# Weight transfers of the expert stage: two pieces in one transfer, or each piece in its own

## The chip, the cores and the metric

The kernel runs on one core of a Trainium2 chip. The metric is the device time of one execution in microseconds (us). Data move between device memory and the core's on-chip memory by 16 DMA engines; the engines that compute are TensorE (PE), VectorE (DVE), ScalarE (ACT) and GpSimd (POOL). SyncE (SP) computes nothing here: it issues nearly all loads.

## What is computed

A trunk of two layers over 256 tokens of width 1024, in float32. Each layer has a mixer (stick-breaking attention, a state-space scan and a short convolution, gated and summed) and then a feed-forward part: dense in the first layer, eight experts in the second. The change touches only the loading of the experts' weights, which the reference uses so:

```python
D_MODEL, SEQ, FF_DIM, N_EXPERTS, TOP_K = 1024, 256, 3584, 8, 2

def swiglu(x, w_gate, w_up, w_down):
    return (jax.nn.silu(x @ w_gate) * (x @ w_up)) @ w_down

def moe_swiglu(xn, w_router, w_gate, w_up, w_down):
    logits = (xn @ w_router).astype(jnp.float32)
    top_vals, top_idx = lax.top_k(logits, TOP_K)
    ...
    for e in range(N_EXPERTS):
        out = out + combine[..., e:e + 1].astype(xn.dtype) * swiglu(xn, w_gate[e], w_up[e], w_down[e])
    return out
```

`w_gate[e]` and `w_up[e]` are 1024 x 3584, `w_down[e]` is 3584 x 1024: 14.7 MB each, 44 MB per expert, 352 MB for all eight.

## The kernel before, in words

The kernel runs the mixer of layer 0, its dense part, the mixer of layer 1, the routing, and then the experts one after the other. An expert's work is three blocks in a row, `g` (gate), `u` (up) and `d` (down); the kernel calls one expert an item. `BLOCKS` lists them, 24 in all.

The weights pass through one ring in on-chip memory, `moe_ring`, 128 partitions by 22 x 1792 words. It is filled in pieces called atoms. A unit of gate or up is one eighth of the matrix (128 rows of 3584 words, one row per partition) and has two atoms of 1792 words (`HW`), the left and the right half of its columns. A unit of down is four or two rows of 1024 words in every partition (`D_ROWS = [4, 4, 4, 2]`, for each of two halves of the matrix) and has as many atoms. So an item has 8 + 8 + 8 units. `PLACE` gives each atom its place in the ring: one after the other, back to word 0 when the next does not fit; an atom is never split.

`pieces_of(n, u)` (L155) says which atoms of a unit are moved by one transfer: it returns ranges of atoms. A range starts at atom 0, wherever the next place does not follow the last one, and at every atom while the ring is filled for the first time (`s < FIRST_TURN`, the first eleven units: gate and the first up units of item 0). `load_piece` issues one such range as one `dma_start` on SP, whose completion adds 16 to the semaphore `moe_full` of the unit. For item 0, whose expert is known beforehand, a unit's 128 rows are neighbours in memory; for the others partition p takes row 8p + u, so the rows of a unit lie eight rows apart, and down takes rows of 1024 words that lie together in a group of 14.

`load_block` (L677) issues a block unit by unit in the order of the ring. Ahead of a unit it waits until the units that had its places are used (`unit_used`, raised by PE after the last matmul of a unit). Before block `d` of item 0 and before each later expert SP also waits for, or reads, the list of experts. On PE, `unit(n, u, i)` waits until `moe_full` has counted all pieces of the unit (`full_at`, which counts with `pieces_of`); only then do its matmuls run. In `gate_or_up` (L1207) they take the left half and the right half of a unit in turn, in `down` (L1231) the rows two at a time. Items 1, 3, 5 and 7 have two groups of 32 token slots, the others three, so the latter have more matmuls for the same weights. A loop for further items, beyond the eighth, is issued the same way; it is entered only where an expert has too many tokens.

Of the kernel before, what the change touches and what calls it, by code (L numbers as in the profile page):

```python
# [7 lines left out]
def trunk_kernel(nc, x, gain_mix, w_in, lam_re, lam_im, log_dt, b_re, b_im, c_re, c_im, ssm_d, w_glu,  # L8
# [95 lines left out]
    BLOCKS = [(kind, i) for i in range(NE) for kind in ("g", "u", "d")]  # L104
# [5 lines left out]
    def atom_of(kind):  # L110
        return D if kind == "d" else HW
# [38 lines left out]
    FIRST_TURN = next(s for s in range(1, len(UNITS)) if 0 in PLACE[UNITS[s]])  # L150
# [4 lines left out]
    def pieces_of(n, u):  # L155

        s, places, size = SEQ[n, u], PLACE[n, u], atom_of(BLOCKS[n][0])
        starts = [a for a in range(len(places))
                  if a == 0 or s < FIRST_TURN or places[a] != places[a - 1] + size]
        return list(zip(starts, starts[1:] + [len(places)]))  # L160
    assert USED_AT[LOOP_AT] == UNROLLED * USED and SEQ[LOOP_AT, 0] == UNROLLED * ITEM_UNITS
    assert SEQ[LOOP_AT, 0] % MOE_SEMS == 0
# [5 lines left out]
    def full_at(n, u):  # L168
        s = SEQ[n, u]
        return sum(len(pieces_of(*UNITS[r])) for r in range(s % MOE_SEMS, s + 1, MOE_SEMS))  # L170

    def full_per_item(n, u):
        first = SEQ[LOOP_AT, 0] + SEQ[n, u] % MOE_SEMS
        return sum(len(pieces_of(*UNITS[r])) for r in range(first, first + ITEM_UNITS, MOE_SEMS))
# [103 lines left out]
    with ctx:  # L278
# [355 lines left out]
        def _(sp):  # L634
# [42 lines left out]
            def load_block(n, e, waited=0, shift=0, freed=freed_at):  # L677
                for u in range(units_in(BLOCKS[n][0])):
                    if SEQ[n, u] < FIRST_TURN:
                        continue  # L680
                    if freed(n, u) > waited:
                        waited = freed(n, u)
                        sp.wait_ge(unit_used, shift + waited)
                    for first, end in pieces_of(n, u):
                        if (SEQ[n, u], first) not in FIRST_ATOMS:
                            load_piece(n, u, first, end, e, BLOCKS[n][1] == 0)
                return waited
# [1564 lines left out]
```

## Time and profile before

| what | us |
|---|---|
| median of 3 runs | 1511.45 |
| lowest and highest run | 1510.21, 1514.07 |
| the profiled execution | 1509.94 |
| its span, from the first instruction to the last | 1508.1 |
| PE busy | 1449.3 (96%) |
| DVE, ACT, POOL busy | 602.8, 346.9, 219.3 |
| experts' loads with all DMA engines busy, from the windows | about 757 to 1490 |

The profile shows for each engine when it is busy, and for each idle stretch which event ended it. Matmuls are pipelined and their ends are modelled, so a PE that is shown as busy is not at its peak. A DMA transfer has a time of issue, when SP hands it over, and a landing, when its semaphore is complete; between them it stands in a queue or moves. The DMA share is the mean share of the 16 engines' time in which a packet was under way; packets that overlap on an engine count twice, so it can be a little over 1.

### The profile page before, as it was taken

Reading aid. Unit: us, or ns where it says so; the run is one execution under the profiler, and the core shown is the slowest. Engines: PE = TensorE matmul, PEld = TensorE weight load, DVE = VectorE, ACT = ScalarE, POOL = GpSimd, SP = SyncE. Lnnn points to the kernel's source line nnn. Section 1 sums busy time; section 2 is a strip of 40 time slices with the busy share of each in tenths; the row PEclk is TensorE's granted clock in tenths of the full one; section 3 lists DMA queues with packets and bytes.
Section 4 is the critical chain, followed back from the end, with each engine's and each line's share of the span. In section 5 each row is a group of like instructions: output and inputs, shape, how many; then the busy total and the mean of one; then the engine's idle time right before and its main releaser. Section 6 shows DMA issues by size and latency. Waiting matters only on the chain.

```text
span 1508.1 us, 29028 instructions
## 1 busy us (share of the span) xinstructions
PE 1449.3 (96%) x13015; PEld 898.4 (60%) x13015; DVE 602.8 (40%) x925; ACT 346.9 (23%) x426; POOL 219.3 (15%) x279
## 2 busy tenths in 40 slices
PE   7899999999999999999999999999899997999986
PEld 6898999999999989994333333333233332333321
DVE  5898777755556578654021210212003002102111
ACT  5543355444445453331100000000000000000001
POOL 3447379300000047200000000000000000000000
PEclk9999999999999999999999999999999999999998
DMA  9572474555564462598999999999999999999994
GB/s 264 179 218 96 126 252 163 201 188 176 188 197 144 136 217 84 196 402 351 370 412 423 425 426 425 425 426 425 426 426 425 426 427 424 425 425 426 426 424 200
DMA packets 127310, 468.08 MB, mean 310 GB/s; under 512 B 8400, under 2 KB 93392, under 8 KB 104016
## 3 DMA queue, kind: packets, MB, share of 16 engines
q1 hardware_dynamic: 124272, 464.54, 78.7%
q8 instruction: 104, 1.70, 0.5%
q0 software_dynamic: 416, 1.05, 0.3%
q10 hardware_dynamic: 2496, 0.61, 0.2%
q14 instruction: 22, 0.18, 0.0%
HBM read 461.98 MB, written 1.05 MB: 307 GB/s over the span
## 4 chain that ended last, share of the span: by engine, by line
PE 54%; DMA 12%; ACT 1%; DVE 1%; POOL 1%; issue 1%; DVEq 0%; SPq 0%; ACTq 0%; POOLq 0%
PE work L1207 13%; PE acc L1231 12%; PE work L813 11%; PE acc L1207 10%; DMA moe_ring<-in_moe_w_down 7%; DMA moe_ring<-in_moe_w_up 4%; PE ssm_y L1207 3%; PE acc L1156 1%; PE acc L1164 1%; PE acc L813 0%; POOL attn L2107 0%; PE work L840 0%; POOL rtmp L2195 0%; PE acc L904 0%; PE acc L1180 0%
## 5 line engine op out<-in xcount | busy, mean ns | idle before, releaser
L813 PE MATMUL work<-xs,parts 128*128 128x256 f32 x3600 | 452.7, 285 | 10.6 <-DVE parts L1579 5.4
L813 PEld LDWEIGHTS work<-xs,parts 128*128 128x128 f32 x3600 | 440.8, 190 | 15.9 <-issue 11.2
L1579 DVE TENSOR_TENSOR parts<-ring,parts 128x2048 fp32r<-128x2048 f32 x94 | 221.8, 2364 | 106.2 <-ACT parts L1307 105.9
L1207 PE MATMUL work<-moe_ring,arena 128*32 128x448 f32 x2560 | 263.6, 541 | 0.0
L1231 PE MATMUL acc<-moe_ring,arena 128*32 128x512 f32 x2240 | 246.2, 596 | 15.4 <-DMA moe_ring<-in_moe_w_down 15.3
L1207 PE MATMUL acc<-moe_ring,arena 128*32 128x448 f32 x2048 | 217.1, 542 | 12.6 <-DMA moe_ring<-in_moe_w_up 9.7
L1307 ACT ACTIVATE parts<-ring 128x2048 fp32r<-128x2048 f32 x94 | 179.2, 1910 | 85.3 <-PE work L813 61.8
L1231 PEld LDWEIGHTS acc<-moe_ring,arena 128*32 128x32 f32 x2240 | 72.4, 110 | 187.4 <-issue 163.9
L1207 PEld LDWEIGHTS work<-moe_ring,arena 128*32 128x32 f32 x2560 | 84.3, 111 | 157.8 <-issue 157.1
L1207 PEld LDWEIGHTS acc<-moe_ring,arena 128*32 128x32 f32 x2048 | 63.7, 110 | 142.2 <-issue 124.6
L2014 DVE STREAM_TRANSPOSE arena<-acc 128x768 f32<-128x768 f32 x7 | 6.9, 983 | 209.8 <-PE acc L1180 209.8
L813 PE MATMUL acc<-hs,parts 128*128 128x256 f32 x672 | 79.0, 277 | 1.3 <-DVE hs L1822 1.3
L813 PEld LDWEIGHTS acc<-hs,parts 128*128 128x128 f32 x672 | 77.7, 188 | 1.4 <-DVE parts L1579 1.4
L1516 ACT ACTIVATE arena<-acc 96x512 f32<-96x512 f32 x4 | 2.4, 592 | 295.5 <-PE acc L1231 295.5
L1500 ACT ACTIVATE arena<-acc 128x448 f32<-128x448 f32 x16 | 7.8, 542 | 248.9 <-PE ssm_y L1207 149.3
L2107 POOL TENSOR_SCALAR_AFFINE_SELECT attn<-attn 128x512 f32<-128x512 f32 x16 | 22.4, 1398 | 289.8 <-DVE attn L1724 269.0
L1984 DVE SCALAR_TENSOR_TENSOR arena<-acc,arena 128x512 f32<-128x512 f32 x28 | 21.0, 751 | 107.6 <-PE acc L1156 106.1
L1207 PE MATMUL ssm_y<-moe_ring,arena 128*32 128x448 f32 x512 | 60.0, 539 | 0.0
L1512 ACT ACTIVATE arena<-acc 64x256 f32<-64x256 f32 x4 | 1.5, 377 | 231.3 <-PE acc L1231 231.3
L2030 DVE TENSOR_TENSOR arena<-arena,acc 64x512 f32<-64x512 f32 x4 | 2.7, 679 | 123.2 <-ACT arena L1517 123.2
L2006 DVE TENSOR_TENSOR arena<-arena,acc 128x448 f32<-128x448 f32 x16 | 9.2, 618 | 92.0 <-PE ssm_y L1207 49.3
L1419 ACT ACTIVATE sig<-work 128x256 f32<-128x256 f32 x48 | 18.4, 383 | 107.8 <-PE work L813 107.8
(334 smaller groups left out, 1111.5 us busy)
## 6 DMA issues: line engine op xcount, KB each, us to landing
moe_ring<-in_moe_w_up SPq DMA_DIRECT2D x60, 1792.0 KB, 32.3
moe_ring<-in_moe_w_gate SPq DMA_DIRECT2D x56, 1792.0 KB, 29.9
moe_ring<-in_moe_w_down SPq DMA_DIRECT2D x43, 2048.0 KB, 31.6
ring<-in_w_in SPq DMA_DIRECT2D x44, 1024.0 KB, 7.0
moe_ring<-in_moe_w_down SPq DMA_DIRECT2D x18, 1024.0 KB, 33.1
ring<-in_dense_w_gate SPq DMA_DIRECT2D x14, 1024.0 KB, 5.1
ring<-in_dense_w_up SPq DMA_DIRECT2D x14, 1024.0 KB, 5.1
ring<-in_dense_w_down SPq DMA_DIRECT2D x14, 1024.0 KB, 5.0
```

Source lines behind the costliest of these rows:

```text
L813: last = nc.tensor.matmul(out_ap, a, b, start=start and n == 0, stop=stop and n == len(pairs) - 1, skip_group_check=shared)
L1156: nc.tensor.matmul(acc[:, half, :], sel[0:few, t * P:t * P + P], y_out[0:few, half * OUT_COLS:half * OUT_COLS + OUT_COLS], start=True, sto ...
L1164: nc.tensor.matmul(x_rows[GRP * q:GRP * q + GRP, g * XQ:g * XQ + XQ], picks[:, t, g * GRP:g * GRP + GRP], xn_tok[:, t, q * XQ:q * XQ + XQ] ...
L1207: last = nc.tensor.matmul(banks[g][GRP * q:GRP * q + GRP, 0:CHUNK], x, w[k][half][:, at_col:at_col + CHUNK], start=k == 0, stop=k == KT - ...
L1231: last = nc.tensor.matmul(acc[GRP * q:GRP * q + GRP, b, :], eh[:, half, D_FIRST[u] + f + kk, g * GRP:g * GRP + GRP], w[f + kk][:, col * OU ...
L1307: nc.scalar.activation(parts[:, s % PARTS, 0, :], ring[:, n % RING, :], ACT.Copy)\
L1419: nc.scalar.activation(sig[:, n % 2, :], bank[:, 0:L], ACT.Sigmoid).then_inc(sig_ready, 1)
L1500: nc.scalar.activation(erow[:, half, g, :], banks[g][:, 0:CHUNK], ACT.Silu).then_inc(silu_set, 1)
L1579: tt(parts[:, s % PARTS, 1, :], ring[:, n % RING, :], parts[:, s % PARTS, 0, :].bitcast(F32), ALU.subtract).then_inc(lo_ready, 1)
L1984: stt(h_tok[:, t, lo:lo + OUT_COLS], acc[:, half, :], own_share[:, t:t + 1], h_tok[:, t, lo:lo + OUT_COLS], ALU.mult, ALU.add).then_inc(ad ...
L2006: tt(erow[:, half, g, :], erow[:, half, g, :], banks[g][:, 0:CHUNK], ALU.mult).then_inc(erow_ready, 1)
L2107: last = nc.gpsimd.affine_select(out=blk, in_=blk, compare_op=ALU.is_gt, fill=0.0, base=0, pattern=[[0, HB], [1, P]], channel_multiplier=-1)
```

## The change

One line of `pieces_of` is changed and one added. The rule "a range starts at atom 0" becomes "a range starts at every atom of a gate or up unit, and at every second atom of a down unit". Everything else follows from that: each half of a gate or up unit is a transfer of its own, 128 x 1792 words instead of 128 x 3584, and a down unit of four rows is two transfers of 128 x 2048 words. `full_at` counts more pieces, so PE waits for a larger number, which is reached when the whole unit has landed, as before. `freed_at` does not depend on the pieces.

```diff
@@ -155,8 +155,9 @@
     def pieces_of(n, u):
 
         s, places, size = SEQ[n, u], PLACE[n, u], atom_of(BLOCKS[n][0])
+        together = 2 if BLOCKS[n][0] == "d" else 1
         starts = [a for a in range(len(places))
-                  if a == 0 or s < FIRST_TURN or places[a] != places[a - 1] + size]
+                  if a % together == 0 or s < FIRST_TURN or places[a] != places[a - 1] + size]
         return list(zip(starts, starts[1:] + [len(places)]))
```

On SP, the first block of down weights (`d` of item 0) stands so before; the sizes behind a transfer are partitions x words, and the ring wraps inside the sixth of the eight units:

```order
L758 ISA x2
L675 DMA moe_ring<-in_moe_w_down 128x4096 [waits unit_used] x3
L675 DMA moe_ring<-in_moe_w_down 128x2048
L675 DMA moe_ring<-in_moe_w_down 128x4096 [waits unit_used]
L675 DMA moe_ring<-in_moe_w_down 128x3072 [waits unit_used]
L675 DMA moe_ring<-in_moe_w_down 128x1024
L675 DMA moe_ring<-in_moe_w_down 128x4096 [waits unit_used]
L675 DMA moe_ring<-in_moe_w_down 128x2048
```

And the same block of SP in the changed kernel, whose lines are numbered one higher:

```order
L676 DMA moe_ring<-in_moe_w_down 128x2048 [waits unit_used]
L676 DMA moe_ring<-in_moe_w_down 128x2048
L676 DMA moe_ring<-in_moe_w_down 128x2048 [waits unit_used]
L676 DMA moe_ring<-in_moe_w_down 128x2048
L676 DMA moe_ring<-in_moe_w_down 128x2048 [waits unit_used]
L676 DMA moe_ring<-in_moe_w_down 128x2048 x2
L676 DMA moe_ring<-in_moe_w_down 128x2048 [waits unit_used]
L676 DMA moe_ring<-in_moe_w_down 128x2048
L676 DMA moe_ring<-in_moe_w_down 128x2048 [waits unit_used]
L676 DMA moe_ring<-in_moe_w_down 128x1024 x2
L676 DMA moe_ring<-in_moe_w_down 128x2048 [waits unit_used]
L676 DMA moe_ring<-in_moe_w_down 128x2048 x2
```

Nine transfers have become fifteen; the waits stand at the same units.

On SP, further on, where the up block of item 1 follows the reading of an expert's number and the down block begins (ISA is register work or a wait of SP's own), before:

```order
L760 TENSOR_LOAD items
L760 ISA x2
L675 DMA moe_ring<-in_moe_w_up 128x3584 [waits unit_used] x8
L675 DMA moe_ring<-in_moe_w_down 128x4096 [waits unit_used]
L675 ISA [waits unit_used]
L675 DMA moe_ring<-in_moe_w_down 128x4096
```

The end of that up block and the start of the down block in the changed kernel:

```order
L676 DMA moe_ring<-in_moe_w_up 128x1792 [waits unit_used]
L676 DMA moe_ring<-in_moe_w_up 128x1792
L676 DMA moe_ring<-in_moe_w_down 128x2048 [waits unit_used]
L676 ISA
L676 DMA moe_ring<-in_moe_w_down 128x2048
L676 ISA [waits unit_used]
L676 DMA moe_ring<-in_moe_w_down 128x2048
```

Each unit's wait stands ahead of its first piece, and the second piece follows without one.

## Rows read from the trace of the kernel before

**Rows 1.** The page's head, GB/s in 40 slices of the span, and the packets

```profile
span 1508.1 us, 29028 instructions
...
GB/s 264 179 218 96 126 252 163 201 188 176 188 197 144 136 217 84 196 402 351 370 412 423 425 426 425 425 426 425 426 426 425 426 427 424 425 425 426 426 424 200
DMA packets 127310, 468.08 MB, mean 310 GB/s; under 512 B 8400, under 2 KB 93392, under 8 KB 104016
```

**Rows 2.** Windows: stretch, length, busy time of each engine, clock, DMA share, GB/s

```profile
core 0: us, PE busy (x) PEld busy (x) DVE busy (x) ACT busy (x) POOL busy (x), PEclk, DMA share, GB/s
...
690.00:757.00 67.00, 67.00 (x734) 24.09 (x726) 8.88 (x37) 3.81 (x8) 0.00 (x0) 1.00 0.93 362
757.00:800.00 43.00, 43.00 (x416) 13.19 (x409) 11.45 (x19) 1.78 (x3) 0.00 (x0) 1.00 1.00 413
...
1000.00:1100.00 100.00, 94.70 (x928) 31.82 (x927) 15.48 (x30) 2.60 (x6) 0.00 (x0) 1.00 1.01 426
1100.00:1200.00 100.00, 100.00 (x1028) 33.22 (x1026) 14.74 (x27) 4.61 (x9) 0.00 (x0) 1.00 1.01 425
```

**Rows 3.** The chain that ended last, its end: start us, length us, what

```profile
1448.78 41.30 DMA moe_ring<-in_moe_w_down
1490.12 5.40 PE acc L1231 x48
```

**Rows 4.** PE's waits from 690 us on: us in total, times, longest

```profile
PE acc L1231 <- DMA moe_ring<-in_moe_w_down: 15.3, 12, 2.1
PE acc L1207 <- DMA moe_ring<-in_moe_w_up: 9.7, 8, 2.6
PE acc L1207 <- issue: 2.9, 2, 1.5
```

**Rows 5.** SP's waits over the span, same columns

```profile
SPq L675 <- PE work L1207: 454.1, 112, 9.2
...
SPq L675 <- PE acc L1231: 168.3, 48, 7.2
```

**Rows 6.** DMA issues over the span: count, KB each, median us to landing

```profile
moe_ring<-in_moe_w_up SPq DMA_DIRECT2D x60, 1792.0 KB, 32.3
moe_ring<-in_moe_w_gate SPq DMA_DIRECT2D x56, 1792.0 KB, 29.9
moe_ring<-in_moe_w_down SPq DMA_DIRECT2D x43, 2048.0 KB, 31.6
...
moe_ring<-in_moe_w_down SPq DMA_DIRECT2D x18, 1024.0 KB, 33.1
...
moe_ring<-in_moe_w_down SPq DMA_DIRECT2D x4, 1536.0 KB, 25.4
```

**Rows 7.** DMA from 654 to 674 us: packets by size; per queue packets, MB, share

```profile
DMA packets 1315, 8.39 MB, mean 419 GB/s; under 512 B 146, under 2 KB 146, under 8 KB 1314
...
q1 hardware_dynamic: 1314, 8.37, 101.2%
q8 instruction: 1, 0.02, 0.3%
```

**Rows 8.** DMA from 870 to 928 us, the same

```profile
DMA packets 1943, 24.72 MB, mean 426 GB/s; under 512 B 219, under 2 KB 219, under 8 KB 219
...
q1 hardware_dynamic: 1939, 24.66, 100.3%
q8 instruction: 4, 0.07, 0.5%
```

**Rows 9.** SP's issue of gate transfers: ns min/median/max, first and last start

```profile
L675 SPq DMA_DIRECT2D moe_ring<-in_moe_w_gate x72: 328/333/6988, 625.5 to 1395.8; - x72
```

**Rows 10.** SP's timeline, 690 to 760 us: start, length, what, count

```profile
690.11 18.37 SPq L675 DMA_DIRECT2D moe_ring<-in_moe_w_up  x5
717.17 32.40 SPq L675 DMA_DIRECT2D moe_ring<-in_moe_w_down  x9
```

**Rows 11.** Windows near the end of loading, columns as in rows 2

```profile
1480.00:1490.00 10.00, 7.28 (x64) 2.06 (x64) 0.00 (x0) 0.00 (x0) 0.00 (x0) 1.00 0.53 221
```

## The prediction

> **What bounds the kernel now.** I read the slices of the page first. From the 22nd of the 40 slices to the 39th the core's DMA moves 423 to 427 GB/s in every slice [rows 1]. That is the mixture-of-experts stage, whose weights are the largest part of the bytes. The windows say which resource is late there. Between 1000 and 1100 us PE is busy for 94.70 of 100 us, between 1100 and 1200 us for all of it, and in both the 16 DMA engines show a share of 1.01 [rows 2]. So PE sometimes has nothing to do and the DMA engines always have. From 757 us on no window shows them below 1.00 until the last loads run out; between 690 and 757 us they show 0.93 [rows 2].
>
> The chain of waits agrees at its end: the last long step is a down transfer, issued at 1448.78 us and taking 41.30 us until PE can start at 1490.12 [rows 3]. The waits of PE in this stage name only moe_ring transfers of any size: 15.3 us for down weights, 9.7 us for up weights [rows 4]. SP, which issues the transfers, waits 454.1 and 168.3 us for PE to give ring places back [rows 5], yet that is not the limit: an issued transfer lands a median 30 us and more later [rows 6], so several are queued whenever SP waits. After the last landing come only the last matmuls, the exit of expert 8 and the output, some 18 us, which the change leaves alone. One more thing bears on the end: in the last ten microseconds of loading the share is 0.53 while PE still waits for pieces [rows 11, 3], so some of the 16 engines finish before others and the last decides.
>
> So from 757 to about 1490 us the time is what the DMA engines need for a fixed number of bytes. Any extra engine time per byte moves the end one for one, and PE, with idle time, hides nothing.
>
> **What the change does, and how often.** No byte, no PE instruction and no wait moves. Transfers are cut: 60 up and 56 gate transfers of 1792 KB become two of 896 KB each, 43 down transfers of 2048 KB become two of 1024 KB, four of 1536 KB become a pair and a single; those of 1024 KB stay [rows 6]. That is 116 + 43 + 4 = 163 more transfers. A transfer is 128 partition rows, one packet per row, eight per engine, and 16 packets of a few bytes that raise the semaphore: the counts under 512 B in both stretches below are an eighth of the others [rows 7, 8]. So each engine gets 8 x 163 = 1304 more data packets and 163 more small ones.
>
> **The price of one cut.** The trace holds both sizes. Between 654 and 674 us only first-turn pieces of 896 KB flow, packets of 7168 B: 1314 - 146 = 1168 of them in 20 us, or 20 x 16 / 1168 = 274.0 ns of an engine's time each, everything included [rows 7]. Between 870 and 928 us only 1792 KB transfers flow, packets of 14336 B: 1939 - 219 = 1720 in 58 us, 539.5 ns each [rows 8]. Two small ones against a large one: 548.0 - 539.5 = 8.5 ns. The instruction fetches (q8) take 0.3% of the first stretch and 0.5% of the second; without them the two are 273.2 and 536.8 ns, a difference of 9.5 ns. Eight pairs make **0.076 us per cut transfer**. The bounds: 8.5 ns gives 0.068 us; counting busy time in place of elapsed time (101.2% and 100.3% of the engines [rows 7, 8], thus 277.3 and 541.1 ns) gives 13.5 ns or 0.108 us. I take 0.076, since elapsed time is what moves the end and overlapped packets count twice in busy time. The rates say the same: 8.37 MB in 20 us is 418.5 GB/s, 24.66 MB in 58 us is 425.2, or 1.6%; of 733 us that is 11.7 us.
>
> For down transfers no long stretch holds 8192 B packets alone. The least they can cost is nothing, the most 0.108 us like the others; I take 0.076 because the nearest rows, gate and up, have packets nearly as large and a row pitch as wide.
>
> **The sum.** Cuts whose transfers are issued between 690 and 757 us fall where the engines stand partly idle, waiting for ring places: five up transfers and the nine of the first down block, which become fifteen [rows 2, 10], so 5 + 6 = 11 cuts. Their 0.8 us hides in that idle time (7% of 67 us is 4.7); uncovered, it is added. The other 152 stand in the saturated stretch: 152 x 0.076 = 11.6 us, of which about 111 gate and up cuts make 8.4 and 41 down cuts 3.1. SP's own work is covered: an issue takes 333 ns [rows 9], 163 of them 54 us, while SP stands waiting over 600 us [rows 5]; two issues per unit take 0.7 us against the 4.3 us in which the unit's bytes flow. Without the queue of transfers ahead (30 us) they would be late by 0.33 us per unit at most, some 54 us. PE waits for both halves of a unit as before, so no matmul starts earlier.
>
> The profiled execution took 1509.94 us, and 1509.94 + 11.6 = 1521.5. The median of the runs is 1511.45, 1.5 us above the profiled one, which gives 1523.1. I forecast the middle, **1522 us**. With the low price on gate and up and nothing for down: 111 x 0.068 = 7.5 us, 1517.5. With the high price on all 163: 17.6 us, 1527.6 on the profiled execution and 1529 on the median.
>
> A rule of the Trainium skill speaks against the change: "DMA: Bandwidth & Descriptors", section "Rules for kernel authors", wants at least 1 MiB per DMA for most bandwidth, and the section on the anatomy of a DMA gives a fixed cost of about 2.0 us for each. As a direction the trace agrees: 418.5 against 425.2 GB/s [rows 7, 8].
>
> **Rivals.**
> (a) *Each transfer pays a fixed time that nothing overlaps.* From rows: 1168 packets are 9.125 transfers in 20 us, 2.192 us each; 1720 are 13.44 in 58 us, 4.316 us each. The fixed part in the flow is 2 x 2.192 - 4.316 = 0.068 us, which is the price above and no more. If a fixed microsecond were paid on the cuts in the saturated stretch, 152 us would come on top, about 1662. No saturated stretch leaves room for that. By the page's 2.0 us the estimate would be 304 us, about 1814; the trace disagrees by a factor of nearly thirty.
> (b) *The price is mostly hidden, and nothing measurable changes.* The first-turn stretch differs from the later ones: for the first expert a unit's rows lie next to each other in memory, later they are eight units apart, and some smaller traffic came just before. If the 1.6% belongs to that and not to the packets, a cut costs next to nothing, and the end moves by 0 to 3 us: 1510 to 1514. It decides from a price under about 0.03 us per cut (152 x 0.03 = 4.6 us). For it: between 757 and 800 us large transfers also went at only 413 GB/s [rows 2], so a rate can be low for other reasons. Against it: the first-turn stretch shows a share of 101.2%, no idle engine.
> The Trainium skill, same page, "Why small descriptors are slow", has about 3 cycles of overhead per packet: with 32 B a cycle, 3 of some 450 cycles of a 14336 B packet. As an estimate that is 0.7% of 733 us, 5 us, and (b) would then end at 1515 to 1516; the rows show 1.6%, more than twice that.
> (c) *The cut pieces do worse at the wide row pitch*, or the queue runs thin as between 757 and 800 us: 413 in place of 426 GB/s over 733 us is 23 us more, 1533. For it: that stretch is the first with the wide pitch. Against it: the same transfers later flow at 425.2 [rows 8].
> (d) *Faster.* Smaller packets let instruction fetches through sooner on a shared engine. What can be won is PE's idle time that isn't a wait for weights, 2.9 us in two places [rows 4], and the end is set by weights. Only a rate above 426 GB/s could give more, and no window shows one.
>
> **How the numbers follow.** My forecast (engine time per packet, 1517 to 1529) has 0.76, (b) 0.14, (c) 0.07, (a) 0.01, (d) 0.02. A measurement of this kernel tells about 0.3% from no change, 4.5 us, so the limits are 1507 and 1516. Slower: the forecast, (a) and (c), 0.84; the same: most of (b) and (d), 0.14; faster: 0.02. The range must leave out no more than 0.2: it takes the whole of the forecast's bounds and the upper edge of (b), 1513 to 1530.
>
> **What would show it.** In the changed kernel: the page counts 163 x 144 = 23,472 more packets. In windows between 800 and 1400 us the rate falls from 425 to about 418 or 419 GB/s at an unchanged share of 1.00 to 1.01. The busy time of PE stays, and its waits for moe_ring grow by about 10 us. The stretch before 690 us is unchanged, as is the part after the last landing. I would be wrong if the rate stays at 425 (then (b)), if the share falls below 1.00 in the middle of the stage (the queue ran dry, (c)), or if the rate falls to 413 or less with full share.

## The result, and the profile after

The changed kernel takes 1522.05 us (median of 4 runs, 1521.35 to 1522.57), against 1510.83 us for the kernel before in the same comparison: a ratio of 1.0069, 95% interval [1.0056, 1.0081]. The medians are 11.2 us apart; the ratio, to which the interval belongs, makes it 10.4 us (8.5 to 12.2), where 11.6 were forecast. Microseconds with an interval are ratios times the time before, here and below. Its profiled execution has a span of 1520.8 us.

The page of the changed kernel, the lines that answer to [rows 1], and from its chain of waits the shares by line:

```profile
span 1520.8 us, 29439 instructions
...
GB/s 263 174 212 102 126 248 170 191 194 168 197 191 167 126 193 84 235 405 327 394 409 417 420 418 418 419 418 420 420 418 420 419 419 421 418 419 419 419 420 195
DMA packets 150786, 468.13 MB, mean 308 GB/s; under 512 B 11008, under 2 KB 96000, under 8 KB 136832
...
PE work L1208 13%; PE acc L1232 12%; PE work L814 11%; PE acc L1208 10%; SPq L676 6%; DMA moe_ring<-in_moe_w_down 5%; PE ssm_y L1208 3%; PE acc L1157 2%; PE acc L1165 1%; PE acc L814 0%; POOL attn L2108 0%; PE work L841 0%; PE work L1270 0%
```

The same bytes pass, in 23,476 more packets, and the second half of the span runs at 417 to 421 GB/s in place of 423 to 427. Windows of the changed kernel, columns as in [rows 2]:

```profile
690.00:757.00 67.00, 67.00 (x730) 24.05 (x726) 9.99 (x44) 3.81 (x8) 0.00 (x0) 1.00 0.91 354
757.00:800.00 43.00, 43.00 (x416) 13.21 (x412) 10.78 (x18) 0.56 (x1) 0.00 (x0) 1.00 1.01 408
...
1000.00:1100.00 100.00, 90.11 (x878) 30.12 (x878) 15.32 (x29) 2.60 (x6) 0.00 (x0) 1.00 1.01 419
1100.00:1200.00 100.00, 100.00 (x1022) 33.42 (x1018) 14.23 (x26) 2.83 (x6) 0.00 (x0) 1.00 1.01 419
```

The share is still 1.01: the engines are as busy as before and move 419 GB/s in place of 425 or 426. PE has 9.9 us to spare between 1000 and 1100 us where it had 5.3. The stretch that stood for the large packets in [rows 8], 870 to 928 us, now holds small ones alone:

```profile
DMA packets 3810, 24.31 MB, mean 419 GB/s; under 512 B 424, under 2 KB 424, under 8 KB 3806
...
q1 hardware_dynamic: 3806, 24.24, 101.1%
q8 instruction: 4, 0.07, 0.5%
```

That is 3806 - 424 = 3382 packets of 7168 B in 58 us, 274.4 ns of an engine's time each (274.0 in [rows 7], where the rows were neighbours in memory). Two of them less one large packet of 539.5 ns: 9.3 ns. The two sizes of row make a line, on which a packet takes 9.3 ns and 37.9 ns for every 1024 B. PE's waits from 690 us on, then the last two steps of the chain of the experts' stage, answering to [rows 4] and [rows 3]:

```profile
PE acc L1232 <- DMA moe_ring<-in_moe_w_down: 21.7, 15, 2.2
PE acc L1208 <- DMA moe_ring<-in_moe_w_up: 12.5, 9, 2.7
PE acc L1208 <- issue: 3.1, 2, 1.6
```

```profile
1475.12 26.41 DMA moe_ring<-in_moe_w_down
1501.56 5.40 PE acc L1232 x48
```

PE waits 9.2 us longer for weights. The last landing for which PE waits ends at 1501.56 in place of 1490.12 us, 11.4 us later, and the 5.40 us of matmuls behind it are the same. As before the change [rows 11], the share is already low in the last 10 us ahead of it, so the engines seem not to finish together:

```profile
1490.00:1500.00 10.00, 7.28 (x64) 2.06 (x64) 0.00 (x0) 0.00 (x0) 0.00 (x0) 1.00 0.67 279
```

One thing was not foreseen. SP's issues, its waits for PE, and how long a transfer takes from issue to landing, answering to [rows 9], [rows 5] and [rows 6]:

```profile
L676 SPq DMA_DIRECT2D moe_ring<-in_moe_w_gate x128: 327/1729/6987, 627.0 to 1409.4; - x128
```

```profile
SPq L676 <- PE work L1208: 150.7, 57, 9.2
...
SPq L676 <- PE acc L1232: 29.8, 11, 4.3
```

```profile
moe_ring<-in_moe_w_gate SPq DMA_DIRECT2D x128, 896.0 KB, 22.9
moe_ring<-in_moe_w_up SPq DMA_DIRECT2D x128, 896.0 KB, 22.3
moe_ring<-in_moe_w_down SPq DMA_DIRECT2D x108, 1024.0 KB, 24.4
```

An issue now takes SP a median 1.73 us, not 0.33, and transfers land 22 to 24 us after it, not 30 to 33. SP stands at the issue itself in place of waiting for PE (180.5 us in place of 622.4), and this is why SPq L676 appears in the chain with 6%. Whether it costs time was the question for the experiments, beside the forecast's own: is the price one per packet or one per transfer, does it hold for the down weights, and does it go on below and above these sizes?

### The profile page after: what moved, and what is told of

Its sections match the earlier page's. It is cut to its first block, busy times and chain, and to the rows that moved or that the text cites. A ratio compares the mean times of both kernels' runs of the same rounds, so it can differ in the third digit from the quotient of the medians.

```text
span 1520.8 us, 29439 instructions
## 1 busy us (share of the span) xinstructions
PE 1451.7 (95%) x13015; PEld 898.0 (59%) x13015; DVE 602.5 (40%) x925; ACT 347.1 (23%) x426; POOL 219.6 (14%) x279
## 4 chain that ended last, share of the span: by engine, by line
PE 55%; SPq 6%; DMA 5%; POOL 1%; ACT 1%; DVE 1%; issue 1%; DVEq 0%; ACTq 0%; POOLq 0%
PE work L1208 13%; PE acc L1232 12%; PE work L814 11%; PE acc L1208 10%; SPq L676 6%; DMA moe_ring<-in_moe_w_down 5%; PE ssm_y L1208 3%; PE acc L1157 2%; PE acc L1165 1%; PE acc L814 0%; POOL attn L2108 0%; PE work L841 0%; PE work L1270 0%; POOL rtmp L2196 0%; PE acc L1270 0%
## 6 DMA issues: line engine op xcount, KB each, us to landing
moe_ring<-in_moe_w_gate SPq DMA_DIRECT2D x128, 896.0 KB, 22.9
moe_ring<-in_moe_w_up SPq DMA_DIRECT2D x128, 896.0 KB, 22.3
```

## The experiments

The theory is the forecast's: in the stretch where the DMA engines never rest, each extra data packet takes some 9 ns of its engine, 0.076 us for a transfer cut in two. The main rival is a price per transfer: issue, a place in the queue, semaphore. All ratios are to the kernel before, run on the same chip.

**Gate and up alone, down alone.** The change in two parts:

```diff
-        together = 2 if BLOCKS[n][0] == "d" else 1
+        together = 4 if BLOCKS[n][0] == "d" else 1     (gate and up alone)
+        together = 2                                   (down alone)
```

> Only gate and up units are cut into halves (116 cuts, 5 of them in the stretch before 757 us where the engines stand partly idle); down weights come four rows at a time as before. Theory, 0.076 us of each engine's time per cut: 111 x 0.076 = 8.4 us more than before, ratio 1.0056. Rival, the cost sits in the down transfers: nothing, 1.000. The shares of this run and of the run that cuts down alone should add up to the 1.0069 of the whole change.

> Only down units are cut, into transfers of two rows (47 cuts, 6 of them before 757 us); gate and up as before. Theory, 0.076 us per cut as for gate and up: 41 x 0.076 = 3.1 us, ratio 1.0021. Rival, packets of 8192 B cost nothing: 1.000; at the high price of 0.108 us, 4.4 us, 1.0029.

Gate and up alone: 1518.76 us, 1.0047 [1.0033, 1.0061]. Down alone: 1515.09 us, 1.0025 [1.0016, 1.0034]. With 1511.28 us before, that is 7.1 and 3.8 us; 8.4 and 3.1 were expected, both inside their intervals, and together they make 1.0072 against the 1.0069 of the whole change. For a down cut that is 0.092 us (0.059 to 0.125), so the time excludes a price of nothing and cannot tell 0.076 from the high price of 0.108 us. A stretch of the down run says more: between 834 and 862 us only packets of 8192 B pass.

```profile
DMA packets 1620, 11.77 MB, mean 420 GB/s; under 512 B 185, under 2 KB 185, under 8 KB 185
...
q1 hardware_dynamic: 1618, 11.74, 100.8%
```

These are 1618 - 185 = 1433 packets in 28 us, 312.6 ns each. The line through the packets of gate and up gives 274.4 + 37.9 = 312.3 ns for this size, so the down packets fit the same line, with its 9.3 ns.

**Packets without transfers, transfers without packets.** The first kernel keeps every transfer and gives the whole gate and up transfers of items 1 to 7 rows of half the length; for this it loads other weights than the matmuls want, so its output is not the reference's, while bytes, waits and matmuls stay. The second (`cuts` is 2 there) issues every whole transfer as two, one for the even and one for the odd partitions.

```diff
+                elif end - first == NSET:                                  (packets)
+                    row = min(u, KT - 2)
+                    w = w.rearrange("(p f) n -> p f n", p=P)[:, row:row + 2, 0:HW]
+                    to = to.rearrange("p (f n) -> p f n", f=2)
```

```diff
-                sp.dma_start(to, w).then_inc(moe_full[sem_of(n, u)], 16)
+                for c in range(cuts):                                      (transfers)
+                    sp.dma_start(to[c::cuts], w[c::cuts]).then_inc(moe_full[sem_of(n, u)], 16)
```

> The number of transfers is that of the kernel before, but each whole gate or up transfer of items 1 to 7 (111) moves 128 x 2 runs of 7168 B in place of 128 runs of 14336 B: it reads the left halves of two neighbouring rows of the weights (so the experts' results are not those of the reference; the bytes, the waits and the matmuls are as before). Theory, the price is per data packet: 0.076 us less some 10 ns for the semaphore packet is about 0.066 us, 111 x 0.066 = 7.3 us, ratio 1.0048, at 419 GB/s in the gate and up stretches. Rival, the price is per transfer (issue, queue place, semaphore): no change, 1.000, at 425 GB/s.

> Twice the transfers with packets as large as before: each whole gate or up transfer and each four-row down transfer is issued as two of 64 partitions (every second partition), packets of 14336 and 16384 B. 159 more transfers, no more data packets. Theory: only 159 more semaphore packets on each engine, at about 10 ns each (busy, from the page's packet counts) 1.6 us, ratio 1.001. Rival, the price is per transfer: 152 x 0.076 = 11.6 us, 1.0077. If the queue holds a fixed number of transfers, landing times fall as in the changed kernel (from about 31 to about 23 us), which by the theory costs nothing.

Packets alone: 1519.77 us, 1.0052 [1.0038, 1.0066], 7.9 us (7.3 expected). Transfers alone: 1511.61 us, 1.0001 [0.9992, 1.0010]. The rival, which wanted 1.000 and 1.0077, falls. DMA from 870 to 928 us in the kernel with more packets:

```profile
DMA packets 3590, 24.28 MB, mean 419 GB/s; under 512 B 208, under 2 KB 208, under 8 KB 3586
...
q1 hardware_dynamic: 3586, 24.21, 100.9%
```

The same stretch in the kernel with more transfers:

```profile
DMA packets 2151, 24.71 MB, mean 426 GB/s; under 512 B 428, under 2 KB 428, under 8 KB 428
...
q1 hardware_dynamic: 2147, 24.65, 100.3%
```

Half the semaphore packets and short rows give 419 GB/s; twice the semaphore packets and long rows give 426. The semaphore packets that I had priced at 1.6 us cost nothing that can be told (-1.2 to 1.5 us). So transfers of 896 KB are no slower than those of 1792 KB as long as their rows are 14336 B long.

The same two kernels bear on what holds SP. Its issues of up transfers and its waits for PE, which were 454.1 and 168.3 us before [rows 5], with more packets and then with more transfers:

```profile
L679 SPq DMA_DIRECT2D moe_ring<-in_moe_w_up x68: 327/3992/9573, 649.8 to 1432.5; - x68
...
SPq L679 <- PE work L1211: 340.2, 96, 9.2
...
SPq L679 <- PE acc L1235: 83.7, 27, 4.7
```

```profile
L683 SPq DMA_DIRECT2D moe_ring<-in_moe_w_up x128: 328/547/5694, 649.3 to 1426.3; - x128
...
SPq L683 <- PE work L1215: 325.9, 99, 9.2
...
SPq L683 <- PE acc L1239: 111.5, 40, 6.4
```

With rows halved and the transfers as before, an up issue takes a median 3.99 us; with 159 more transfers and the data packets as before, 0.55, where it was 0.33. But both keep SP at its issues about equally long in sum: its waits for PE fall from 622.4 us to 423.9 with more packets and 437.4 with more transfers. Nor do the landings fit a fixed number of packets or of transfers: from issue to landing a gate and an up transfer take 30.4 and 29.2 us with more packets, 25.4 and 28.7 with more transfers, where it was 29.9 and 32.3 before and 22.9 and 22.3 in the changed kernel. I read this as a queue ahead of the engines that is finite, with an issue that lasts until there is room; what its bound counts, packets, transfers or both, these runs leave open.

**Quarters.** Gate and up in pieces of 3584 B per row, down row by row:

```diff
-        together = 2 if BLOCKS[n][0] == "d" else 1
+        together = 1
...
+    def cuts_of(n, u):
+        return 2 if BLOCKS[n][0] != "d" and SEQ[n, u] >= FIRST_TURN else 1
...
+                        sp.dma_start(to[:, c * part:c * part + part], w[:, c * part:c * part + part])\
+                            .then_inc(moe_full[sem_of(n, u)], 16)
```

> Cut once more: gate and up units after the first turn of the ring go in quarters (packets of 3584 B), down weights row by row (4096 B): 714 transfers in place of 209, 505 more, of which some 20 lie in the stretch before 757 us. Theory, every extra packet costs the same whatever its size: 485 x 0.076 = 37 us, ratio 1.0244, the DMA share still 1.00 to 1.01 and about 405 GB/s from 800 to 1400 us. The queue seems to hold a number of packets, so landing times should halve again, to about 12 us. Rival, the queue then runs dry when PE is late in giving places back: share below 1.00 in the middle of the stage and a ratio above 1.03.

1545.84 us, 1.0229 [1.0214, 1.0245]: 34.6 us for about 485 cuts, 0.071 us each; 37 us were expected, at the upper end of the interval (32.4 to 37.0). DMA from 870 to 928 us, where only packets of 3584 B pass:

```profile
DMA packets 7357, 23.51 MB, mean 405 GB/s; under 512 B 814, under 2 KB 814, under 8 KB 7352
...
q1 hardware_dynamic: 7352, 23.44, 102.4%
```

These are 6538 packets, 141.9 ns each; two of them less one of 274.4 ns is 9.5 ns. The price goes on at half the size. Two windows and the landings:

```profile
1000.00:1100.00 100.00, 82.93 (x805) 26.27 (x807) 13.72 (x27) 2.60 (x6) 0.00 (x0) 0.98 1.03 407
1100.00:1200.00 100.00, 100.00 (x1014) 33.68 (x1010) 15.74 (x28) 2.83 (x6) 0.00 (x0) 1.00 1.03 406
```

```profile
moe_ring<-in_moe_w_up SPq DMA_DIRECT2D x244, 448.0 KB, 12.2
moe_ring<-in_moe_w_gate SPq DMA_DIRECT2D x224, 448.0 KB, 12.3
```

The queue is down to some 12 us and shows no sign of running dry: the share is 1.03 in both windows, and a cut costs no more than before. A shorter queue as such cost nothing that can be told here.

**The other way: pairs.** Two neighbouring units in one transfer, in rows of 28672 B, wherever they lie together in the ring; PE and SP wait for both.

```diff
+                if kind != "d" and u % 2 and with_next(n, u - 1):
+                    to = moe_ring[:, lo - 2 * HW:lo + 2 * HW].rearrange("p (f n) -> p f n", f=2)
+                    w = w.rearrange("(p f) n -> p f n", p=P)[:, u - 1:u + 1, :]
```

> The other way: two neighbouring gate or up units of items 1 to 7 come in one transfer wherever their four pieces lie together in the ring (49 pairs), in packets of 28672 B; PE waits for both units of a pair before the first. Theory, 49 fewer cuts: 49 x 0.076 = 3.7 us less than before, ratio 0.9975, at 428 or 429 GB/s where only pairs flow. Rival, larger packets gain nothing (they are split, or the price only shows below 14336 B): 1.000; second rival, waiting for a pair makes PE late and SP's places come free later: slower than 1.000, with a share below 1.00.

> As the pairs, and two neighbouring down units of items 1 to 7 in one transfer too where they lie together (23 more, packets of 32768 or 24576 B); the last two units of the last item stay apart, so that the end does not wait for more. Theory: 72 x 0.076 = 5.5 us less than before, ratio 0.9964. Rivals as for the pairs.

Pairs: 1511.46 us, 0.9998 [0.9989, 1.0007]. Pairs and down: 1513.79 us, 1.0013 [1.0004, 1.0022]. Neither gain came. The windows of the pairs run say where it went:

```profile
757.00:800.00 43.00, 43.00 (x416) 13.19 (x412) 11.41 (x19) 1.77 (x3) 0.00 (x0) 1.00 0.92 384
800.00:900.00 100.00, 99.98 (x982) 33.44 (x978) 16.50 (x32) 2.60 (x6) 0.00 (x0) 1.00 1.01 429
```

From 800 to 1400 us the rate is up, 427 to 429 in place of 425 or 426 GB/s, so larger packets do gain. But between 757 and 800 us, where little is queued yet, SP now waits until PE has given back the places of two units. It starts on the gate of item 1 some 7 us later, before and with pairs:

```profile
753.48 32.20 SPq L675 DMA_DIRECT2D moe_ring<-in_moe_w_gate  x8
```

```profile
760.28 25.43 SPq L679 DMA_DIRECT2D moe_ring<-in_moe_w_gate  x4
```

So the engines stand idle: 384 GB/s in place of 413 [rows 2] is 7% of 43 us, 3.0 us of the 3.7 expected. In the run with down pairs the end is late as well, as its chain shows:

```profile
1449.12 35.89 DMA moe_ring<-in_moe_w_down
1485.15 12.26 PE acc L1257 x112
```

The matmuls behind the last landing that PE waits for take 12.26 us in place of 5.40, since PE had stood waiting for a whole pair (its longest wait for down weights is 4.5 us, where it was 2.1). Both readings were then tried: pairs from item 2 on only, and down pairs in items 2 to 6 only.

```diff
-        if ... or i == 0 or (kind, i, u) == ("d", NE - 1, D_UNITS - 2):
+        if ... or i < 2 or kind == "d":                                    (pairs later)
+        if ... or i < 2 or (kind, i) == ("d", NE - 1):                     (pairs and down later)
```

> Pairs of gate or up units in one transfer as in the pairs run, but only from item 2 on (42 pairs); item 1 is loaded as before, because in the pairs run the engines stood idle between 757 and 800 us (384 in place of 413 GB/s, 8% of 43 us, about 3 us), where SP waits for PE to give back two places at a time. Theory: the price per packet holds above 14336 B too and only that idle time took the gain away: 42 x 0.076 = 3.2 us less than before, ratio 0.9979, about 428 GB/s from 900 us on, and 757 to 800 us as before (1.00, 413). Rival, the pairs lose as much elsewhere (PE's later waits): 1.000.

> As the later pairs, and neighbouring down units of items 2 to 6 in one transfer (17 more, 59 in all); the last item's down units stay single, because in the run with all down pairs PE stood waiting for a pair at the end and had 12.3 us of matmuls left after it in place of 5.4. Theory: 59 x 0.076 = 4.5 us less than before, ratio 0.9970, with 5.4 us of matmuls behind the last landing as before. Rival, as for the later pairs: 1.000.

Pairs later: 1509.12 us, 0.9985 [0.9975, 0.9994]. Pairs and down later: 1508.76 us, 0.9980 [0.9970, 0.9989]. Expected were 0.9979 and 0.9970. Both runs are faster than the kernel before; the middle values are smaller than forecast, though the intervals still hold the forecasts, the second at its edge. Windows and the end of the chain in the last of them:

```profile
757.00:800.00 43.00, 43.00 (x416) 13.20 (x412) 11.40 (x19) 1.78 (x3) 0.00 (x0) 1.00 1.00 409
...
1000.00:1100.00 100.00, 94.22 (x913) 31.82 (x915) 15.32 (x29) 2.60 (x6) 0.00 (x0) 0.97 1.00 429
1100.00:1200.00 100.00, 100.00 (x1022) 33.39 (x1018) 14.88 (x27) 4.61 (x9) 0.00 (x0) 1.00 1.01 430
```

```profile
1450.11 35.70 DMA moe_ring<-in_moe_w_down
1485.86 5.40 PE acc L1257 x48
```

The engines are busy from 757 us on, the rate is 427 to 430 GB/s from 800 to 1400 us, and 5.40 us of matmuls stand behind the last landing. This version is 3.0 us faster than the kernel before (1.7 to 4.5) and 13 us faster than the changed one by the two ratios.

## Why the prediction was right, and where a step missed

*DMA engines bound the stage, and nothing hides their time.* So it was: share 1.01 from 757 us until the loads run out, PE busy 1451.7 us for 1449.3, and 9.2 us more of its waits where about 10 were forecast.

*Count and price of the cuts.* 23,476 more packets (23,472 forecast), 9.3 ns per pair of packets (9.5), 419 GB/s (418 or 419). The choice of elapsed over busy time was the right one: 0.108 us for each of 152 cuts would have been 16.4 us, above the 12.2 at the upper end of the measurement.

*The down price,* a guess between 0 and 0.108 us: the down run gives 3.8 us (2.4 to 5.1) for 41 exposed cuts, against 3.1. So it was more than nothing; that it is 0.076 and not 0.108 rests on the packets of 312.6 ns, where 312.3 were in line with gate and up.

*The 11 hidden cuts.* SP began the first block behind that stretch at 753.48 us before and 754.50 after, 1.0 us later. It had already begun the stretch 1.3 us later (690.11 and 691.46), ahead of any cut. So the stretch itself lost nothing. Of the 12.7 us between the two spans 1.0 stood there before the first exposed cut, 10.4 came between that block and the last landing, which is what the ratio gives for the kernel, and 1.3 behind the last landing. The prediction had both ends unchanged; the runs do not say where these 2.3 us come from.

*The step that missed: SP's work.* I took an issue at its 333 ns and called it covered. It took 1.73 us, and SP's waits for PE, which were to cover it, fell from 622.4 to 180.5 us. The conclusion, that this costs no time, held, by my reading for a reason that I had not given: while SP is held the queue is full, so the engines do not starve. The run with quarters agrees with its share of 1.03; no run tests it alone.

*The semaphore packets* were a part of the price by my count and cost nothing that the transfers run can tell. The price of a cut lies in its eight data packets per engine: the packets run pays 0.071 us for each of 111 transfers, with no semaphore packet more.

*Rivals.* (a) falls with the transfers run: 159 more transfers, 1.0001. (b) falls with [rows 8] against its answer: the wide row pitch gives 274.4 ns, the first turn 274.0. (c) falls with the rate of 419 at full share. (d) falls with the time. The rule of the Trainium skill ("DMA: Bandwidth & Descriptors", "Rules for kernel authors") to use 1 MiB or more per DMA pointed the right way here, but through the rows that a larger transfer happened to have: the transfers run at 896 KB lost nothing. The estimate from the same page's "Why small descriptors are slow", some 5 us, is half of what was measured. The 2.0 us that rival (a) took from that page of the Trainium skill, its section "Anatomy of one DMA — SWDGE (gpsimd) path", are given there for transfers issued from GpSimd; these are issued from SP.

## What to carry to other kernels

Where the DMA engines never rest, ask how long the contiguous row of each packet is, not how large the transfer is: here each extra data packet cost about 9 ns of one engine between rows of 14336 B and of 3584 B, halving rows of 14336 B cost about 1.6% of the rate, and doubling them still gained (427 to 430 for 425 or 426 GB/s). Joining transfers paid here only where a queue was already standing; where the issue still waited for the consumer to give places back, or where the last matmuls waited for a landing, the larger piece gave the gain back. A cut of the rows, made without splitting the wait behind it, bought nothing and cost its packets; splitting the wait as well was not tried.

## What the runs showed of the hardware that was not expected

By the readings above, the queue between SP and the engines is finite, and where it is full SP spends the time at the issue. In the changed kernel a gate transfer lands 22.9 us after the start of its issue, of which 1.7 us are the issue: 21.2 us at 274 ns are about 77 packets on each engine. With quarters it is 12.3 - 0.8 = 11.5 us (the median issue of its gate transfers took 806 ns) at 141.9 ns: some 81. These two agree, but both kernels send eight data packets per engine and transfer, so it is also about ten transfers in both. The packets run sends sixteen: its up transfers give 29.2 - 4.0 = 25.2 us at about 274 ns, some 92 packets or six transfers. So it is not a fixed number of transfers, and a fixed number of packets fits only roughly. These are estimates; the bound itself was not measured alone.
